# A two-layer decoder on one core: the seventh sample's pages go to the memory of z, x is restored earlier on GpSimd, the attention work is written in another order

## The chip, the core and the metric

The kernel runs on one core of a Trainium2 chip. TensorE (PE) multiplies matrices into PSUM banks, VectorE (DVE) and ScalarE (ACT) work on SBUF and PSUM, GpSimd (POOL) does a few elementwise steps and issues some transfers, and SyncE (SP) issues the loads. The engines wait for one another only through semaphores. The metric is the device time of one execution in microseconds; smaller is better.

## The reference, cut to what matters

Two layers work on 256 prompt tokens and on 8 samples with one new token each. All values are float32.

```python
def decoder_layer(x, pos, lp, past):
    x = layer_norm(ALPHA * x + 0.5 * swiglu(x, ...first ffn...), ...)
    y, st = token_mixing(x, pos, lp, past)
    x = layer_norm(ALPHA * x + y, ...)
    x = layer_norm(ALPHA * x + 0.5 * swiglu(x, ...second ffn...), ...)
    return x, st
```

`token_mixing` projects x with `w_in` and has three branches: A (dilated attention), B (attention over compressed blocks, over selected blocks, and over a window, mixed by gates) and C (a gated linear recurrence). Each branch is normalised by its root mean square, and the three together go through `w_out`. The prompt attends to itself. Each sample attends also to its caches: 1,024 positions of keys and values that lie in 8 pages named by a page table, 512 positions of the window, and a dilated selection of `cache_a`. The new keys and values are outputs as well, and so are the states of C.

## The kernel before, in words

Activations are kept transposed: 264 columns (256 prompt tokens and 8 samples) over 128 partitions. To keep float32 precision with a fast matmul, weights and x are split into a high and a low part, and each product is three matmuls (`product`, lines 882 to 884). `x_high` is a view over the memory of `z`; the tile `z` itself holds the sum before the next layer norm and is not written between the projection by `w_in` and the projection by `w_out`. There are 16 chunks of 128 output columns in the projection (`in_chunk`); the semaphore `proj_full` counts them, and the last one is the last reader of `x_high`, but for one step: GpSimd adds the two parts again to restore x (line 702), which the residual after `w_out` needs.

The attention of a layer begins while the last chunks are projected. Its order is written out by hand, as one list of calls for each of PE, ACT and DVE; an engine works through its own list and stops at the first call whose semaphore is not there yet. The names in the lists:

- `scores`, `mask`, `pair_exp`, `norm`, `turn`/`pair_turn`, `values`, `collect` are the steps of ten pairs of heads of the prompt, numbered 0 to 9; `block_scores`, `block_mask`, `block_norm`, `block_turn` are those of the compressed blocks.
- `row_tile(n)` turns a chunk back to token rows (lines 1185 and 2061).
- `key_tile(b, i)` turns keys of sample b's cache (line 1218); i = 0 and 1 are the pages, 2 is the window, 3 is `cache_a`. ACT writes the turned keys back over the cache (line 1699).
- `sample_start`, `sample_blocks`, `sample_gates`, `sample_scores`, `turn_keys`, `turn_own`, `sample_values`, `sample_out` with a second argument 0 or 1 work on samples 0 to 3 and 4 to 7. `sample_values(l, 0)` is the last reader of the caches 0 to 3 and raises `ring_used`.
- `group_stat`, `sample_stat`, `scale_group`, `scale_samples` are the normalisation of the branches. `project_c` (line 1146) multiplies C's part by `w_out` for the first four of eight output groups; `project` (line 1082) does the rest.

Eight caches of 2 MB each have six places: four in the tile `ring` and two slots of `weights`. Cache 6 takes the place of cache 0 and cache 7 that of cache 3. So SyncE loads caches 0 to 5, waits for `ring_used`, and then issues caches 6 and 7 and the first part of `w_out`. A cache is 8 page transfers of 128 KB (line 523; for samples 3 to 7 SyncE loads the page number from the table ahead of each, line 514), one transfer for the window (line 527) and three for `cache_a` (lines 531 to 534). All transfers of a cache raise one semaphore, and every `key_tile` of it waits for all of them.

At the start x is transposed chunk by chunk, and DVE copies each chunk from PSUM twice (x at line 1813, its rounded form `x_high` at line 1814) and makes the low part (line 1809). At the end PE turns x back, DVE copies six pieces to `stage` (line 2556), and GpSimd stores the output with two transfers for each half (lines 709 and 710).

Of the kernel before, what the change touches and what calls it, by code (L numbers as in the profile page):

```python
# [44 lines left out]
ROW_ORDER = (BSV, BSK, BWV, BWK, BCV, AK0, AK0 + 1, BCK, AV1, AV0)  # L45
SQUARE_ORDER, STAT_ORDER, STD_ORDER = (1, 2, 0, 3, 4, 5), (2, 1, 0, 3, 4, 5), (1, 0)
# [82 lines left out]
def build(nc, x_prompt, x_sample, cache_a_kv, cache_bc_kv, cache_bs_kv, cache_bw_kv, state_c_h, state_c_conv,  # L129
# [6 lines left out]
    with ctx:  # L136
# [123 lines left out]

        def ring_keys(b, i):

            if i < 3:
                return cache_of(b)[:, i * 1024:(i + 1) * 1024].rearrange("p (t n) -> p t n", t=4)[:, :, 0:P]
            return cache_of(b)[:, 3072:4096].rearrange("p (t n) -> p t n", t=2)[:, :, 0:2 * P]
# [82 lines left out]
        kv_in = {home: sem(f"kv_in_{home}") for home in sorted(set(HOME))}  # L348
        ring_used = sem("ring_used")
# [137 lines left out]
        def _(sp):  # L487
# [28 lines left out]
            def load_cache(l, b, parts=range(4)):  # L516

                to, landed_kv = cache_of(b), kv_in[HOME[b]]
                for part in parts:
                    if part < 2:  # L520
                        for p in range(part * 4, part * 4 + 4):
                            page = page_of(b * PAGES + p)
                            sp.dma_start(to[:, p * 256:(p + 1) * 256],  # L523
# [62 lines left out]
            for l in range(DEPTH):  # L586
# [45 lines left out]
                ffn(l, 1, WOUT_USE + 2)  # L632


        @block.gpsimd
        def _(pool):
# [36 lines left out]
            for l in range(DEPTH):  # L673
# [27 lines left out]
                pool.wait_ge(proj_full, (l + 1) * CHUNKS)  # L701
                nc.gpsimd.tensor_tensor(x[:, :, :], x_high[:, :, :].bitcast(F32), mix_x_low[:, :, :].bitcast(F32), ALU.add)\
                    .then_inc(x_restored, 1)
                subtract_mean(3 * l + 1)
                subtract_mean(3 * l + 2)
            for half in range(2):
                col = slice(half * 512, (half + 1) * 512)
                pool.wait_ge(stage_ready, 3 * (half + 1))
                pool.dma_start(y_prompt[0].rearrange("(t p) d -> p t d", p=P)[:, :, col], stage[:, 0:TT, col]).then_inc(y_stored, 16)
                pool.dma_start(y_sample.rearrange("b s d -> (b s) d")[:, col], stage[0:DEC, TT, col]).then_inc(y_stored, 16)  # L710
            pool.wait_ge(rows_stored, 16 * 8 * DEPTH)
            pool.wait_ge(states_stored, 16 * 4 * DEPTH)
            pool.wait_ge(y_stored, 64)
# [3 lines left out]
        def _(pe):  # L717
# [194 lines left out]
            def mix(l):  # L912
# [18 lines left out]
                for n in range(FIRST_PART):  # L931
# [27 lines left out]
                    if n == 11:  # L959
# [4 lines left out]
                              (unturned_ready, l * CHUNKS + CHUNKS - 1), (unturned_ready, l * CHUNKS + CHUNKS)]  # L964
                swap_halves(l, 11)
# [809 lines left out]
        def _(dve):  # L1775
# [11 lines left out]
            def free_v(ins):  # L1787
                ins.then_inc(v_free, 1)
# [850 lines left out]
```

## Time and profile before

| | |
|---|---|
| median of 3 runs | 1344.39 us (1340.19 to 1345.36) |
| profiled execution, its own time | 1345.55 us |
| its span, from the first to the last instruction | 1343.8 us |
| mean granted TensorE clock | 0.956 |
| busy time of PE, DVE, ACT, POOL | 1230.4, 833.8, 553.6, 115.1 us |

The profiled execution is 1.16 us above the median of the runs. Times of rows are microseconds from the start of the span; layer 0 has its attention at about 314 to 437 us, layer 1 at about 960 to 1085 us. The granted clock is a share of full speed: 1.00 is 2.4 GHz and 0.50 is 1.2 GHz. A row of the timeline has a start, a duration, the engine, the line, the operation, its operands and a count; in brackets stands how long the engine had been idle, and what ended the wait.

### The profile page before, as it was taken

What the parts mean: (1) busy time and instruction counts of PE and PEld (TensorE: products, weight loads), DVE (VectorE), ACT (ScalarE), POOL (GpSimd) and SP (SyncE); (2) the same over time, 40 slices, a digit from 0 to 9 for tenths busy, and PEclk for the clock granted to TensorE, in tenths of its full rate; (3) what the DMA queues carried; (4) which work ended last, traced back from release to release, by engine and by line L of the source; (5) the groups of instructions that cost most, each with busy time, mean ns of one, the idle gap of its engine ahead of it and who ended that gap; (6) DMA issues with size and microseconds to landing.
All of it is one profiled execution on the core that took longest, in us unless ns stands there. A gap on an engine that the chain in (4) does not pass through costs nothing.

```text
span 1343.8 us, 25293 instructions
## 1 busy us (share of the span) xinstructions
PE 1230.4 (92%) x9962; PEld 1134.4 (84%) x9962; DVE 833.8 (62%) x1614; ACT 553.6 (41%) x846; POOL 115.1 (9%) x163
## 2 busy tenths in 40 slices
PE   6899999798888989999989999979977999999993
PEld 5899999697566889999989999979855678999992
DVE  3666665766656585655687665576665657655453
ACT  3323233553444353343463333355443526333331
POOL 9100000100200020000040000010020003000001
PEclk9999999899779999999999999989987999999997
DMA  8576656554263435546755666655443533554540
GB/s 273 194 233 204 213 173 214 188 187 138 94 188 89 161 130 171 168 129 188 231 183 177 226 226 184 195 189 191 149 142 101 153 125 133 180 172 146 151 128 33
DMA packets 256945, 226.84 MB, mean 169 GB/s; under 512 B 12692, under 2 KB 239106, under 8 KB 256706
## 3 DMA queue, kind: packets, MB, share of 16 engines
q1 hardware_dynamic: 252642, 220.79, 51.2%
q0 software_dynamic: 4192, 4.53, 1.1%
q8 instruction: 75, 1.23, 0.4%
q14 instruction: 36, 0.29, 0.1%
HBM read 221.42 MB, written 3.86 MB: 168 GB/s over the span
## 4 chain that ended last, share of the span: by engine, by line
PE 72%; DVE 10%; SPq 5%; ACT 5%; issue 3%; POOL 2%; DMA 1%; DVEq 0%; ACTq 0%; POOLq 0%
PE bank L882 20%; PE bank L884 19%; PE bank L883 19%; PE bank L751 7%; DVE w_low L1832 3%; SPq L514 2%; SPq L523 2%; PE bank L1218 2%; ACT x L1488 2%; ACT x_high L1490 1%; DMA ring<-in_cache_a_kv_dram 1%; POOL cmp_w L665 1%; PE bank L1268 1%; DVE rstd L1920 1%; PE bank L1082 1%
## 5 line engine op out<-in xcount | busy, mean ns | idle before, releaser
L882 PE MATMUL bank<-x_high,w_low 128*128 128x264 f32 x1568 | 458.0, 292 | 38.6 <-issue 19.1
L884 PE MATMUL bank<-x_high,w_high 128*128 128x264 f32 x1632 | 471.2, 289 | 0.0
L1832 DVE TENSOR_TENSOR w_low<-weights,w_high 128x2048 fp32r<-128x2048 f32 (+1 forms) x168 | 340.8, 2047 | 76.9 <-ACT w_high L1455 62.6
L883 PE MATMUL bank<-raw_high,w_high 128*128 128x264 f32 x1312 | 376.6, 287 | 0.0
L882 PEld LDWEIGHTS bank<-x_high,w_low 128*128 128x128 f32 x1568 | 301.2, 192 | 55.8 <-issue 37.7
L884 PEld LDWEIGHTS bank<-x_high,w_high 128*128 128x128 f32 x1632 | 311.6, 191 | 0.0
L883 PEld LDWEIGHTS bank<-raw_high,w_high 128*128 128x128 f32 x1312 | 250.0, 191 | 0.0
L882 PE MATMUL bank<-hidden_high,w_low 128*128 128x264 f32 x704 | 200.7, 285 | 0.0
L884 PE MATMUL bank<-hidden_high,w_high 128*128 128x264 f32 x704 | 199.6, 284 | 0.0
L883 PE MATMUL bank<-hidden_low,w_high 128*128 128x264 f32 x704 | 199.1, 283 | 0.0
L1519 ACT ACTIVATE w_high<-weights 128x2048 fp32r<-128x2048 f32 (+1 forms) x76 | 141.0, 1855 | 25.6 <-DMA weights<-in_ffn_wu_dram 23.1
L1525 ACT ACTIVATE shared<-bank 128x264 f32<-128x264 f32 x76 | 29.8, 392 | 278.5 <-PE bank L884 275.0
L1455 ACT ACTIVATE w_high<-weights 128x1408 fp32r<-128x1408 f32 (+1 forms) x92 | 141.5, 1576 | 0.2 <-DMA weights<-in_ffn_wd_dram 0.2
L671 POOL TENSOR_TENSOR z<-z,mean_sb 128x264 f32<-128x264 f32 x45 | 48.0, 1100 | 997.4 <-DVE mean_sb L1912 997.4
L882 PEld LDWEIGHTS bank<-hidden_high,w_low 128*128 128x128 f32 x704 | 132.2, 188 | 0.6 <-issue 0.6
L884 PEld LDWEIGHTS bank<-hidden_high,w_high 128*128 128x128 f32 x704 | 132.5, 188 | 0.0
L883 PEld LDWEIGHTS bank<-hidden_low,w_high 128*128 128x128 f32 x704 | 132.3, 188 | 0.0
L1972 DVE TENSOR_TENSOR shared<-shared,bank 128x264 f32<-128x264 f32 x76 | 32.6, 429 | 156.6 <-PE bank L884 156.6
L883 PE MATMUL bank<-raw_low,w_high 128*128 128x264 f32 (+1 forms) x416 | 119.9, 288 | 0.0
L1465 ACT ACTIVATE ring<-z 128x264 f32<-128x264 f32 x48 | 20.4, 424 | 202.4 <-DVE z L1908 202.4
L883 PEld LDWEIGHTS bank<-raw_low,w_high 128*128 128x128 f32 x416 | 79.9, 192 | 0.5
L1908 DVE SCALAR_TENSOR_TENSOR z<-bank,x 128x264 f32<-128x264 f32 x48 | 20.6, 430 | 69.4 <-PE bank L884 61.1
(350 smaller groups left out, 1595.5 us busy)
## 6 DMA issues: line engine op xcount, KB each, us to landing
weights<-in_ffn_wg_dram SPq DMA_DIRECT2D x44, 1024.0 KB, 5.0
weights<-in_ffn_wu_dram SPq DMA_DIRECT2D x44, 1024.0 KB, 7.4
weights<-in_ffn_wd_dram SPq DMA_DIRECT2D x64, 704.0 KB, 5.9
bc_pages<-in_cache_bc_kv_dram SPq DMA_DIRECT2D x128, 128.0 KB, 2.6
weights<-in_w_in_dram SPq DMA_DIRECT2D x16, 1024.0 KB, 6.0
ring<-in_cache_bs_kv_dram SPq DMA_DIRECT2D x96, 128.0 KB, 2.1
ring<-in_cache_bw_kv_dram SPq DMA_DIRECT2D x12, 512.0 KB, 4.0
weights<-in_cache_bs_kv_dram SPq DMA_DIRECT2D x32, 128.0 KB, 2.2
```

What stands on the lines that cost most here:

```text
L514: return sp.value_load(pt_sb[0:1, at:at + 1], min_val=0, max_val=n_pool - 1)
L523: sp.dma_start(to[:, p * 256:(p + 1) * 256], cache_bs_kv[l, bass.ds(page, 1)].rearrange("o r a h d -> (o r) (a h d)"))\
L671: nc.gpsimd.tensor_tensor(z[:, c, :], z[:, c, :], mean_sb[:, :], ALU.subtract).then_inc(sub_done, 1)
L751: return mm(*a, skip_group_check=True, **k)
L882: mm(out, w_low, v_high, start=start, stop=False)
L883: mm(out, w_high, v_low, start=False, stop=False)
L884: return mm(out, w_high, v_high, start=False, stop=stop)
L1455: go(high(k, half), raw(k, half), ACT.Copy).then_inc(high_done, 1)
L1519: go(high(k, q), raw(k, q), ACT.Copy).then_inc(high_done, 1)
L1525: go(silu[:, q, :], banks[2 * q][:, 0:TOK], ACT.Silu).then_inc(silu_done, 1)
L1832: tt(low(k, half), raw(k, half), high(k, half).bitcast(F32), ALU.subtract).then_inc(low_done, 1)
L1972: tt(h, h, banks[2 * q + 1][:, 0:TOK], ALU.mult).then_inc(hidden_done, 1)
```

## The change

- The eight page transfers of sample 6 go to the memory of `z` (its first 2,048 of 2,112 columns). SyncE issues them right behind cache 5, after a wait for `x_restored`. Only the window and the `cache_a` parts of sample 6 still go to ring place 0 after `ring_used`. Two semaphores (`split_in`) tell the pages from the rest, and `key_tile` and `sample_values` read the pages from `z`.
- GpSimd restores x right after `proj_full`, ahead of its wait for all row tiles, where the row stores come first now.
- The lists of PE, ACT and DVE for the attention stand in another order.
- `project_c` is called four times, for one output group each, instead of once for four.
- At the start ACT copies x out of PSUM, and DVE makes `x_high` from x in SBUF.
- At the end SyncE stores the output in six transfers, one after each piece, instead of GpSimd in four.

```diff
+        SPLIT = 6
+        z_flat = z[:, :, :].rearrange("p c t -> p (c t)")
+        def cache_cols(b, a, e):
+            return z_flat[:, a:e] if b == SPLIT and e <= 2048 else cache_of(b)[:, a:e]
...
                 to, landed_kv = cache_of(b), kv_in[HOME[b]]
+                if b == SPLIT:
+                    landed_kv = split_in[0 if parts[0] < 2 else 1]
...
                 load_cache(l, 5)
+                sp.wait_ge(x_restored, l + 1)
+                load_cache(l, SPLIT, (0, 1))
                 sp.wait_ge(ring_used, 2 * l + 1)
-                load_cache(l, 6)
+                load_cache(l, SPLIT, (2, 3))
                 load_cache(l, 7)
...
+            for half in range(2):
+                col = slice(half * 512, (half + 1) * 512)
+                for t in range(3):
+                    sp.wait_ge(stage_ready, 3 * half + t + 1)
+                    dst = y_prompt[0, t * P:(t + 1) * P, col] if t < TT else y_sample[:, 0, col]
+                    sp.dma_start(dst, stage[0:rows_of(t)[0], t, col]).then_inc(y_stored, 16)
...
+                pool.wait_ge(proj_full, (l + 1) * CHUNKS)
+                nc.gpsimd.tensor_tensor(x[:, :, :], x_high[:, :, :].bitcast(F32), mix_x_low[:, :, :].bitcast(F32), ALU.add)\
+                    .then_inc(x_restored, 1)
                 pool.wait_ge(rows_ready, (l + 1) * ROWS)
...
-                project_c(l)
+                project_c(l, 2)
                 sample_out(l, 1)
+                project_c(l, 3)
                 sample_stat(l)
...
             def key_tile(l, b, i):
-                pe.wait_ge(kv_in[HOME[b]], 16 * 12 * (l * HOME.count(HOME[b]) + HOME[:b + 1].count(HOME[b])))
+                if b == SPLIT:
+                    pe.wait_ge(split_in[0 if i < 2 else 1], 16 * (8 if i < 2 else 4) * (l + 1))
+                else:
+                    pe.wait_ge(kv_in[HOME[b]], 16 * 12 * (l * homes.count(HOME[b]) + homes[:b + 1].count(HOME[b])))
...
+            for c in range(KC):
+                act.wait_ge(v_full, c + 1)
+                go(x[:, c, :], banks[c % 2][:, 0:TOK], ACT.Copy).then_inc(v_free, 1)
...
-                copy(x[:, c, :], ps[:, 0:TOK])
-                free_v(copy(x_high[:, c, :], ps[:, 0:TOK]))
+                dve.wait_ge(v_free, c + 1)
+                step(copy(x_high[:, c, :], x[:, c, :]))
+                low_x(c)
```

SyncE in layer 0, between cache 5 and cache 7 (page transfers are L523 before and L533 after; each has a TENSOR_LOAD of its page number ahead). Before, at the end of cache 5 and the start of cache 6:

```order
L527 DMA ring<-in_cache_bw_kv_dram 128x4x256
L531 DMA ring<-in_cache_a_kv_dram 128x512
L532 DMA ring<-in_cache_a_kv_dram 96x512
L534 DMA ring<-in_cache_a_kv_dram 32x512
L514 TENSOR_LOAD pt_sb [waits ring_used]
L514 ISA x2
L523 ISA
L523 DMA ring<-in_cache_bs_kv_dram 128x256
```

Now, from the last page of sample 6 to the first page of cache 7:

```order
L533 DMA z<-in_cache_bs_kv_dram 128x256
L537 DMA ring<-in_cache_bw_kv_dram 128x4x256 [waits ring_used]
L541 DMA ring<-in_cache_a_kv_dram 128x512
L542 DMA ring<-in_cache_a_kv_dram 96x512
L544 DMA ring<-in_cache_a_kv_dram 32x512
L522 TENSOR_LOAD pt_sb
L522 ISA x2
L533 ISA
L533 DMA ring<-in_cache_bs_kv_dram 128x256
```

Eight page transfers have moved from behind the wait for `ring_used` to ahead of it.

DVE in layer 0, at its first instruction that waits for the last projected chunk (`row_selector`, L2403 before and L2423 now). Before, the five steps of `sample_blocks(l, 0)` stand ahead of it:

```order
L2442 MEMSET shared 128x16 [waits vector_step]
L2443 TENSOR_SCALAR shared<-shared 128x14 [waits vector_step]
L2444 TENSOR_TENSOR shared<-shared,consts 128x14 [waits vector_step]
L2445 TENSOR_REDUCE shared<-shared 128x1 [waits vector_step]
L2446 TENSOR_SCALAR shared<-consts,shared 128x14 [waits vector_step]
L2403 COPY weights<-consts 8x256 [waits proj_full,vector_step]
```

Now they stand behind it, and `rope_sin` (L2072, L2075) behind them:

```order
L2423 COPY weights<-consts 8x256 [waits vector_step,proj_full]
L2458 TENSOR_REDUCE shared<-bank 128x16 [waits vector_step,v_full]
L2461 TENSOR_REDUCE shared<-shared 128x1 [waits v_free]
L2462 MEMSET shared 128x16 [waits vector_step]
L2463 TENSOR_SCALAR shared<-shared 128x14 [waits vector_step]
L2464 TENSOR_TENSOR shared<-shared,consts 128x14 [waits vector_step]
L2465 TENSOR_REDUCE shared<-shared 128x1 [waits vector_step]
L2466 TENSOR_SCALAR shared<-consts,shared 128x14 [waits vector_step]
L2072 TENSOR_TENSOR shared<-bank,consts 128x264 [waits swap_full,vector_step]
L2075 TENSOR_TENSOR shared<-shared 128x264 [waits cos_ready,swap_free]
```

So a TENSOR_TENSOR with two inputs in SBUF (L2444, now L2464) stands behind the same `proj_full` that starts GpSimd's restore of x.

PE at the end of layer 0's attention, behind the last matmul of `sample_values(l, 1)`. Before (`project_c` L1146, `sample_out` L1408, `sample_stat` L751, `project` L1082):

```order
L1146 MATMUL bank<-shared,weights 128x264 [waits a_free,landed0,c_scaled]
L1146 MATMUL bank<-shared,weights 128x264 x3
L1146 MATMUL bank<-shared,weights 128x264 [waits s_free]
L1146 MATMUL bank<-shared,weights 128x264
L1146 MATMUL bank<-shared,weights 128x264 [waits s_free]
L1146 MATMUL bank<-shared,weights 128x264
L1408 MATMUL bank<-consts,weights 128x128 [waits v_free,outs_ready]
L1408 MATMUL bank<-consts,weights 128x128 x2
L751 MATMUL bank<-shared,consts 128x8 [waits rms_sq]
```

Now (the same steps are L1163, L1428, L764):

```order
L1163 MATMUL bank<-shared,weights 128x264 [waits s_free,landed0,c_scaled]
L1163 MATMUL bank<-shared,weights 128x264
L1428 MATMUL bank<-consts,weights 128x128 [waits v_free,outs_ready]
L1428 MATMUL bank<-consts,weights 128x128 x2
L1163 MATMUL bank<-shared,weights 128x264 [waits s_free,landed0,c_scaled]
L1163 MATMUL bank<-shared,weights 128x264
L764 MATMUL bank<-shared,consts 128x8 [waits rms_sq]
```

Two of the four parts of `project_c` stand here, one on either side of `sample_out`; the other two have moved ahead of `sample_values(l, 1)`.

## Rows read from the trace of the kernel before

**Rows 1.** Windows of layer 0: busy time, instruction counts, granted clock, DMA share.

```profile
328.40:362.30 33.90, 25.25 (x193) 16.73 (x192) 21.89 (x80) 13.66 (x42) 9.44 (x9) 0.84 0.44 144
370.75:397.82 27.07, 21.41 (x184) 15.98 (x182) 15.20 (x75) 13.44 (x46) 0.00 (x0) 0.71 0.59 184
397.82:423.08 25.26, 23.62 (x217) 16.84 (x215) 16.71 (x62) 16.70 (x44) 0.00 (x0) 0.97 0.56 138
423.08:436.71 13.63, 10.71 (x151) 8.88 (x152) 8.36 (x24) 1.14 (x6) 0.00 (x0) 1.00 0.19 59
```

**Rows 2.** Windows of layer 1, columns PE, PEld, DVE, ACT, POOL, PEclk, DMA, GB/s.

```profile
1018.20:1045.92 27.72, 21.46 (x182) 16.02 (x183) 15.20 (x75) 13.44 (x46) 0.00 (x0) 0.73 0.57 181
1045.92:1071.33 25.41, 23.78 (x216) 16.83 (x215) 16.72 (x62) 16.71 (x44) 0.00 (x0) 0.96 0.54 136
```

**Rows 3.** Timeline of SyncE's queue, layer 0, end of cache 5, caches 6 and 7.

```profile
340.45 0.43 SPq L527 DMA_DIRECT2D ring<-in_cache_bw_kv_dram  x1
341.95 0.42 SPq L534 DMA_DIRECT2D ring<-in_cache_a_kv_dram  x1
371.53 8.04 SPq L523 DMA_DIRECT2D ring<-in_cache_bs_kv_dram  x8
381.42 0.33 SPq L534 DMA_DIRECT2D ring<-in_cache_a_kv_dram  x1
382.51 8.01 SPq L523 DMA_DIRECT2D ring<-in_cache_bs_kv_dram  x8
390.56 0.44 SPq L527 DMA_DIRECT2D ring<-in_cache_bw_kv_dram  x1
392.06 0.43 SPq L534 DMA_DIRECT2D ring<-in_cache_a_kv_dram  x1
```

**Rows 4.** Timeline of PE at the waits for caches, layer 0, then layer 1.

```profile
385.49 1.12 PE L1218 MATMUL bank<-consts,ring 128*128 128x128 f32 x4 [5.20 <-DMA ring<-in_cache_a_kv_dram]
...
992.24 0.66 PE L1218 MATMUL bank<-consts,ring 128*128 128x128 f32 x4 [2.70 <-DMA ring<-in_cache_a_kv_dram]
```

**Rows 5.** Windows right behind those two waits.

```profile
385.49:400.00 14.51, 14.05 (x105) 10.62 (x106) 8.50 (x38) 6.88 (x19) 0.00 (x0) 0.53 0.74 213
992.24:998.00 5.76, 5.76 (x41) 5.02 (x41) 2.04 (x8) 3.86 (x12) 0.00 (x0) 0.70 0.00 0
```

**Rows 6.** Windows: DVE's steps between 362.50 and 368.62 in layer 0.

```profile
362.50:368.62 6.12, 5.85 (x51) 3.55 (x53) 5.56 (x31) 2.50 (x10) 0.00 (x0) 0.51 0.01 3
```

**Rows 7.** Timeline of GpSimd and DVE while x is restored; then the same DVE line later.

```profile
356.57 4.30 POOL L702 TENSOR_TENSOR x<-x_high,raw_low 128x2112 f32<-128x2112 f32 x1
...
357.65 3.25 DVE L2363 TENSOR_TENSOR shared<-shared 128x4 f32<-128x4 f32 x1
...
365.90 0.16 DVE L2363 TENSOR_TENSOR shared<-shared 128x4 f32<-128x4 f32 x1
```

**Rows 8.** Timeline of PE and DVE at the end of layer 0's attention.

```profile
428.13 3.83 PE L1146 MATMUL bank<-shared,weights 128*128 128x264 f32 x16
429.29 0.41 DVE L2531 COPY weights<-bank 128x256 f32<-128x256 f32 x1
433.31 1.50 PE L751 MATMUL bank<-shared,consts 128*128 128x8 f32 x12 [1.02 <-ACT shared L1723]
436.71 5.48 PE L1082 MATMUL bank<-shared,weights 128*128 128x264 f32 x16 [1.90 <-DVEq L2308]
```

**Rows 9.** Waits in the first 45 us: engine, line, released by, total, times, longest.

```profile
DVE w_low L1832 <- DMA gate_bias<-in_b_gate_dram: 13.4, 1, 13.4
PE bank L882 <- DVE shared L1972: 4.1, 1, 4.1
```

**Rows 10.** Lines, all of the span: DVE's rounding of a chunk from SBUF.

```profile
L1974 DVE CAST hidden_high<-shared x76: 297/298/301, 37.3 to 1251.4; 128x264 fp32r<-128x264 f32 x52, 128x264 f32 x24
```

**Rows 11.** The chain that ended last, its final pieces: start, duration, what.

```profile
1329.95 0.69 DVE shared L2556
1331.74 0.52 POOL out_dram L710
```

**Rows 12.** DMA issues: count, KB each, median us to landing.

```profile
out_dram<-shared POOLq DMA_DIRECT2D x6, 256.0 KB, 2.7
out_dram<-shared POOLq DMA_DIRECT2D x4, 16.0 KB, 2.7
```

More of the change, by code:

```diff
@@ L348, in build @@
         kv_in = {home: sem(f"kv_in_{home}") for home in sorted(set(HOME))}
+        split_in = [sem(f"split_in{i}") for i in range(2)]
         ring_used = sem("ring_used")
@@ L1087, in _ @@
             keys_made, gates_made, block_tile = [0], [0], {}
+            homes = [None if b == SPLIT else HOME[b] for b in range(DEC)]
             def prompt_start(l):
@@ L1213, in key_tile @@
                     if i < 3:
-                        tile = src[:, (4 * i + j) * 256:(4 * i + j) * 256 + P]
+                        tile = cache_cols(b, (4 * i + j) * 256, (4 * i + j) * 256 + P)
                     else:
@@ L2158, in mix @@
+                mask(l, 2)
+                prompt_products(l)
+                norm(l, 0)
+                sample_gates(l, 0)
+                norm(l, 1)
                 norm_window(l, 0)
-                mask_blocks(l, 0, 0)
-                row_tile(l, 15)
+                norm(l, 2)
+                norm_blocks(l, 0)
+                mask(l, 3)
                 prompt_start(l)
-                mask(l, 0)
+                queries(l, 1)
                 turn_keys(l, 0, 2)
                 turn_a(l, 0)
-                mask_blocks(l, 0, 1)
@@ L2166, in mix @@
-                row_tile(l, 14)
-                mask(l, 1)
-                norm(l, 0)
-                norm_blocks(l, 0)
-                mask(l, 2)
+                block_mask(l, 0)
+                collect(l, 0)
+                norm(l, 3)
+                sample_start(l, 1)
                 turn_keys(l, 0, 0)
+                block_norm(l, 0)
                 turn_keys(l, 0, 1)
-                norm(l, 1)
                 turn_own(l, 0)
-                collect(l, 0)
-                block_mask(l, 0)
@@ L2177, in mix @@
-                mask(l, 3)
-                block_norm(l, 0)
-                norm(l, 2)
-                queries(l, 1)
-                norm(l, 3)
                 mask(l, 4)
+                sample_shares(l, 1)
+                mask(l, 5)
+                norm(l, 4)
                 sample_values(l, 0)
-                mask(l, 5)
+                block_mask(l, 1)
                 collect(l, 1)
-                norm(l, 4)
+                norm(l, 5)
+                sample_gates(l, 1)
+                mask(l, 6)
@@ L2187, in mix @@
+                sample_out(l, 0)
+                mask(l, 7)
                 collect(l, 2)
-                block_mask(l, 1)
-                mask(l, 6)
+                norm(l, 6)
                 collect(l, 3)
-                sample_out(l, 0)
+                collect(l, 4)
                 block_norm(l, 1)
-                collect(l, 4)
-                mask(l, 7)
-                sample_start(l, 1)
-                norm(l, 5)
-                sample_shares(l, 1)
-                norm(l, 6)
```

274 lines of the change are left out of this document (134 added, 140 removed).

## The prediction

> **What bounds the kernel now.** I read the chain that ended last first. Most of it is TensorE in the feed-forward stages, which the change doesn't touch. So I cut the attention of layer 0 into windows at four events of TensorE: the last projected chunk (328.4), the end of `sample_values(l, 0)`, which raises `ring_used` (370.75), the first key tile of cache 7 (397.82), the start of `sample_values(l, 1)` (423.08), and the start of `project` (436.71) [rows 1]. The reader is to see that no engine is busy throughout, and that TensorE's granted clock is lowest, 0.71, from `ring_used` to cache 7. Layer 1 looks the same, with 27.72 for 27.07 us there [rows 2].
>
> That window is set by SyncE. After `ring_used` it takes 0.78 us to its first issue, 8.04 us for eight pages of cache 6, and the last transfer, issued at 381.42 [rows 3], lets TensorE go on at 385.49, after 5.20 us without work [rows 4]. In the 14.51 us behind that wait the granted clock is 0.53, so nearly all at 1.2 GHz; behind the shorter wait for cache 5 in layer 1 (2.70 us) a window of 5.76 us has 0.70 [rows 4, 5]. A wait here is paid twice: once as idle time and again as slow matmuls.
>
> **Up to `ring_used`: taken as 0.5 us later.** Cache 4 and 5 load as before; the list no longer makes samples 0 to 3 wait for a key tile of cache 4. Against that, DVE gets steps in front of `turn_own(l, 0)` that it did behind it: `collect`, `block_mask`, one `mask`, `block_norm`, two `norm`, `queries`. They stand between 362.50 and 368.62, so 6.1 us [rows 6]; with `sample_start` some 6.5 us (an estimate). From 328.40 to 362.30 DVE is busy for 21.89 of 33.90 us [rows 1], so 12.0 us are waits or gaps between dependent steps. If all of these stay, `ring_used` comes 6.5 us later; if none does, 21.9 + 6.5 = 28.4 us, 5.5 us earlier. I take the middle, +0.5.
>
> Restoring x moves with its price. It takes GpSimd 4.30 us, and a DVE addition of 128x4 elements that met it took 3.25 us instead of 0.16 [rows 7]. It will now start at about 328.5, where L2464, a small addition with both inputs in SBUF, stands right behind the same wait; I expect 2 to 4 us of block there. TensorE has rows and key tiles of caches 3 and 4 to turn meanwhile, so I count the move as zero within the +0.5; without that cover it would be up to 4 us a layer.
>
> The Trainium skill ("SBUF — State Buffer", section "Who interferes with whom") says that a DVE instruction with two SBUF inputs and a GpSimd instruction that reads SBUF exclude each other for a whole instruction, and that the order of issue decides which one waits. By that rule the block moves and doesn't vanish; the 3.25 us agree.
>
> SyncE's own wait for `x_restored` should cost nothing: x is restored at about 333, and SyncE is busy with caches 4 and 5 until 342.4 [rows 3]. What it queues behind (pages of sample 6, then `ring_used`) has time: eight pages at 8.0 us end at about 351, well before 370.
>
> **From `ring_used` to cache 7's first key tile: 17.4 us.** What is left to issue: 0.78 to the first issue; the window and `cache_a` parts of sample 6, priced at cache 7's own, 390.56 to 392.49, 1.93; 0.76 to the next page (381.75 to 382.51); eight pages 8.01; then from 390.56 to the last issue at 392.06, 1.50; and landing, 385.49 - 381.42 = 4.07 [rows 3, 4]. That makes 17.05; with up to a microsecond more for landing behind `w_out`'s loads I take 17.4, against 27.07 and 27.72 [rows 1, 2]. The gain is 9.7 and 10.3 us.
>
> TensorE will not use all of it. Its work here is 21.41 us busy at a mean clock of 0.71, or 15.2 us at full clock [rows 1]. Pairs 4 and 5, two key tiles of cache 6 (each 1.12 at half clock [rows 4]), `sample_start` and a `block_turn` now come elsewhere, some 4 us, and `turn(6, 0)` comes in, 0.6: about 11.8 us (an estimate). With DVE's pace 13, so it stands still for about 4.4 us at cache 7. The stall moves from cache 6 to cache 7 and shrinks by a fifth.
>
> **From there to `sample_values(l, 1)`: 30.8 us.** Before it is 25.26 us, 1.5 us of it at half clock, so 24.5 at full clock [rows 1]. Half a `turn` goes (0.55), a `block_turn` comes (0.3), and two of four parts of `project_c`, at 3.83 / 2 = 1.9 us [rows 8], of which I let 0.5 fill gaps: 25.6. To this comes the slow clock after the new wait. Between the two known cases, 5.20 us of wait with 0.47 x 14.51 = 6.8 us lost and 2.70 us with 0.30 x 5.76 = 1.7 lost [rows 4, 5], a wait of 4.4 gives 5.2 us in proportion. Bounds: 0 and 6.8.
>
> **From there to `project`: 11.7 instead of 13.63 us.** Before, all of `project_c` (428.13 to 431.9) stands between `sample_values` and `sample_out`, though DVE has copied the sums at 429.70; later TensorE waits 1.02 and 1.90 us [rows 8]. Now `sample_out` follows the copies, and the last part of `project_c` covers the 1.02. That is 1.9 us less, no more than the two parts that went ahead: the split itself moves work into gaps and gains the 0.5 counted above.
>
> **Start: 0.** ACT copies x, and its own first split of weights waits behind that. DVE's copies are shorter from SBUF (0.30 us each [rows 10]) but wait for ACT. I bound the first matmul's shift by 1.5 us either way. It is covered: TensorE stands still for 4.1 us at about 33 to 37 us, because DVE waits 13.4 us for the small parameters that GpSimd issues [rows 9]. Only if those came 4 us earlier would the start count.
>
> The skill's same page and section let fp32 copies between SBUF tiles lock GpSimd out too, from writing transfer descriptors as well. By that rule, eight copies of 0.30 us during GpSimd's issues would put up to 2.4 us on the start and make the sum 2.4 us larger; no row before has such a copy at that time, so this can't be seen yet.
>
> **End: -1.0 us.** GpSimd issues its last store at 1331.74, 1.1 us after DVE's last piece at 1330.64 [rows 11]; with 2.7 us to landing [rows 12] that is 1334.4. SyncE should issue it at about 1330.8 and the last large piece at about 1330.0. At GpSimd's own landing time both are there by 1333.5. The rest of the span, 9.4 us to 1343.8, I leave as it is. Bounds: 0 and -2.
>
> **The sum.** Layer 0: 27.07 + 25.26 + 13.63 = 65.96 before; 0.5 + 17.4 + 30.8 + 11.7 = 60.4 now: -5.6. Layer 1, with 27.72 and 25.41 [rows 2]: -6.4. End: -1.0. Together -13.0, so 1345.55 - 13.0 = 1332.5 for an execution like the profiled one. That one lies 1.2 us above the median; I give 1331.
>
> **Rivals.**
> - *The clock holds.* If the wait at cache 7 is short, because DVE paces TensorE anyway, or doesn't lower the clock, 5.2 us a layer come back: 1331 - 10 = 1321. For it: other stretches with small gaps keep 0.97 to 1.00 [rows 1]. Against: both waits of this size did lower it [rows 5].
> - *Given back.* The wait for cache 7 costs 6.8 us of clock, and DVE's longer list delays `ring_used` by some 4 us more than I take: 1331 + 2 x (1.6 + 4) = 1342. For it: DVE's waits are mostly for results of other engines, and a denser list doesn't remove these.
> - *Slower.* DVE's list holds up both layers: the restore of x blocks L2464 for its full 4.3 us, and the masks, and with them TensorE's banks, start late; DVE also has 6.5 us more to do. With all waits kept, `ring_used` is 6.5 + 4.3 = 10.8 us later, and with 6.8 us of lost clock a layer costs 10.3 + 1.6 more than in the sum: 1331 + 24 = 1355. From a delay of about 6.5 us a layer beyond the sum nothing is gained. Against: TensorE no longer waits for cache 4.
> - *The change doesn't do what it says* can't be excluded for the stores alone: if the 9.4 us behind the last landing depend on the queue, the end is off by a few microseconds either way.
>
> **Chances.** Forecast, 1324 to 1337.5: 0.47. Clock holds: 0.15. Given back: 0.26. Slower: 0.12. Half a per cent is 6.7 us, about what a measurement of this kernel can tell from no change. So faster 0.62, same 0.26, slower 0.12. The range 1318 to 1345 leaves out the best of the second case and the last case with some of the third; the forecast's own range is 1324 to 1337.5.
>
> **What would show it.** Right: pages into `z` issued by about 351 in layer 0, no wait at cache 6's key tiles, a wait of 3 to 6 us at cache 7's first, 17 to 18 us after `ring_used`; the long DVE step beside GpSimd's addition at about 330; `sample_out` within 2 us of `sample_values`. Wrong: `ring_used` after 377 in layer 0, or a wait at cache 5 or at `z`'s pages that is longer than 3 us and drops the clock before `ring_used`.

## The result, and the profile after

The changed kernel takes 1324.54 us in the median (1323.41 to 1326.0), the kernel before, run beside it, 1343.91 us (1340.19 to 1345.36). The ratio is 0.9856, with a 95% interval of 0.9842 to 0.9869: 19.4 us less, where 13 were predicted; the time lies 0.5 us above the lower end of the forecast's range. The profiled execution takes 1323.41 us and its span 1321.6, which is 22.2 us less than the profiled span of before.

The first four rows are windows of layer 0 at the events of [rows 1], with the same columns; the other two are the two middle windows of layer 1 and answer to [rows 2].

```profile
328.48:368.35 39.87, 31.82 (x386) 22.35 (x385) 32.04 (x141) 22.36 (x75) 9.47 (x9) 0.96 0.47 150
368.35:385.95 17.60, 12.57 (x119) 9.73 (x116) 13.07 (x57) 7.90 (x24) 0.00 (x0) 0.93 0.65 203
385.95:415.47 29.52, 26.98 (x220) 18.86 (x220) 14.84 (x56) 17.01 (x44) 0.00 (x0) 0.93 0.55 130
415.47:427.12 11.65, 9.15 (x143) 7.18 (x144) 8.36 (x24) 0.76 (x4) 0.00 (x0) 1.00 0.20 60
...
1005.93:1023.77 17.84, 12.57 (x120) 9.73 (x116) 13.07 (x57) 7.90 (x24) 0.00 (x0) 0.95 0.65 206
1023.77:1053.49 29.72, 27.18 (x219) 18.90 (x220) 14.84 (x55) 17.02 (x44) 0.00 (x0) 0.92 0.51 126
```

The reader can lay these beside the steps of the prediction:

| stretch | layer 0 before | predicted | layer 0 after | layer 1 before, after |
|---|---|---|---|---|
| last chunk to `ring_used` | 42.35 | 42.85 | 39.87 | 43.60, 41.65 |
| to cache 7's first key tile | 27.07 | 17.4 | 17.60 | 27.72, 17.84 |
| to `sample_values(l, 1)` | 25.26 | 30.8 | 29.52 | 25.41, 29.72 |
| to `project` | 13.63 | 11.7 | 11.65 | 13.63, 11.66 |
| sum | 108.31 | 102.75 | 98.64 | 110.36, 100.87 |

Layer 0 gains 9.7 us and layer 1 9.5. From `project` of layer 1 (1084.96 before, 1065.15 after) to the end of the span it is 258.8 before and 256.4 after, so the end gives 2.4. Between the two layers it gives 0.7, and the start nothing: the stretch behind the last chunk of layer 0 begins at 328.40 and 328.48.

SyncE's queue in layer 0 answers to [rows 3]:

```profile
342.35 0.43 SPq L544 DMA_DIRECT2D ring<-in_cache_a_kv_dram  x1
343.54 9.93 SPq L533 DMA_DIRECT2D z<-in_cache_bs_kv_dram  x8
368.48 0.39 SPq L537 DMA_DIRECT2D ring<-in_cache_bw_kv_dram  x1
370.24 0.33 SPq L544 DMA_DIRECT2D ring<-in_cache_a_kv_dram  x1
371.34 8.52 SPq L533 DMA_DIRECT2D ring<-in_cache_bs_kv_dram  x8
...
381.39 0.43 SPq L544 DMA_DIRECT2D ring<-in_cache_a_kv_dram  x1
```

The eight pages of sample 6 are issued by 353.5, 15 us ahead of `ring_used`. Behind it the last transfer of cache 7 goes out at 381.39 instead of 392.06. The timeline of PE in layer 0, which answers to [rows 4], shows where the stall stands now, and the window behind it answers to [rows 5]; the last two rows are a wait for cache 5 in layer 1 and the window behind that:

```profile
347.35 0.87 PE L1238 MATMUL bank<-consts,ring 128*128 128x128 f32 x6 [1.73 <-DMA ring<-in_cache_a_kv_dram]
375.00 1.09 PE L1238 MATMUL bank<-consts,ring 128*128 128x128 f32 x8
385.95 1.11 PE L1238 MATMUL bank<-consts,ring 128*128 128x128 f32 x4 [5.03 <-DMA ring<-in_cache_a_kv_dram]
395.54 0.63 PE L1288 MATMUL bank<-consts,bc_pages 128*128 128x128 f32 x4 [2.17 <-ACT ring L1719]
...
385.95:390.50 4.55, 4.55 (x28) 3.82 (x28) 1.48 (x8) 0.98 (x2) 0.00 (x0) 0.52 1.06 232
...
985.17 1.12 PE L1238 MATMUL bank<-consts,ring 128*128 128x128 f32 x4 [3.75 <-DMA ring<-in_cache_a_kv_dram]
985.17:990.00 4.83, 4.83 (x22) 4.48 (x23) 4.12 (x13) 2.25 (x9) 0.00 (x0) 0.50 0.68 231
```

Cache 6's key tiles (375.00) wait for nothing. At cache 7 TensorE stands still for 5.03 us; the clock is at 1.2 GHz for about 4.5 us behind that, where it was there for most of 14.5 us before. A wait of 2.17 us for ScalarE is new. For cache 5 TensorE waits 1.73 us in layer 0 and 3.75 in layer 1, where the clock falls to 1.2 GHz ahead of `ring_used`.

GpSimd's addition and the block of DVE, which answer to [rows 7], with PE's wait:

```profile
328.72 4.40 POOL L710 TENSOR_TENSOR x<-x_high,raw_low 128x2112 f32<-128x2112 f32 x1 [20.27 <-PE bank L897]
...
329.83 3.33 DVE L2463 TENSOR_SCALAR shared<-shared 128x14 f32<-128x14 f32 x1
...
334.45 0.71 PE L764 MATMUL bank<-shared 64*128 64x128 f32 x8 [3.22 <-DVE shared L2072]
```

The block has moved as predicted, to the instruction ahead of L2464, but TensorE does stand still for it. The tail of the attention answers to [rows 8], and the last pieces of the span to [rows 11]:

```profile
414.38 1.06 PE L1163 MATMUL bank<-shared,weights 128*128 128x264 f32 x4
420.52 1.16 PE L1163 MATMUL bank<-shared,weights 128*128 128x264 f32 x4
422.15 0.55 PE L1428 MATMUL bank<-consts,weights 128*128 128x128 f32 x3 [0.47 <-DVEq L2553]
422.54 1.06 PE L1163 MATMUL bank<-shared,weights 128*128 128x264 f32 x4
423.71 1.50 PE L764 MATMUL bank<-shared,consts 128*128 128x8 f32 x12
427.12 1.34 PE L1098 MATMUL bank<-shared,weights 128*128 128x264 f32 x4 [1.90 <-DVEq L2328]
...
1310.34 0.68 DVE shared L2576
1311.10 0.30 SPq L650 DMA_DIRECT2D out_dram<-shared  x1
```

The 1.02 us wait ahead of `sample_stat` is gone, and the last store is issued 0.1 us behind DVE's last copy. What follows the stores can be read from GpSimd's queue: the end of its wait for all of them (L713 before, L726 now), and its last instruction of some length, a DRAIN. Before, then now:

```profile
L713 POOLq EVENT_SEMAPHORE  x1: 43/43/43, 1334.4 to 1334.4; - x1
L136 POOLq DRAIN  x1: 8884/8884/8884, 1334.7 to 1334.7; - x1
...
L726 POOLq EVENT_SEMAPHORE  x1: 43/43/43, 1312.6 to 1312.6; - x1
L136 POOLq DRAIN  x1: 8557/8557/8557, 1312.8 to 1312.8; - x1
```

### The profile page after: what moved, and what is told of

Same layout as the page of the kernel before. It is cut to its first block, busy times and chain, and to the rows that moved or that the text cites. A ratio compares the mean times of both kernels' runs of the same rounds, so it can differ in the third digit from the quotient of the medians.

```text
span 1321.6 us, 25301 instructions
## 1 busy us (share of the span) xinstructions
PE 1214.8 (92%) x9962; PEld 1124.0 (85%) x9962; DVE 831.8 (63%) x1606; ACT 556.3 (42%) x854; POOL 112.8 (9%) x159
## 3 DMA queue, kind: packets, MB, share of 16 engines
HBM read 221.42 MB, written 3.86 MB: 170 GB/s over the span
## 4 chain that ended last, share of the span: by engine, by line
PE 72%; DVE 11%; ACT 5%; SPq 4%; issue 3%; POOL 2%; DMA 2%; DVEq 0%; POOLq 0%
PE bank L895 20%; PE bank L897 20%; PE bank L896 20%; PE bank L764 7%; DVE w_low L1852 3%; ACT x L1508 2%; SPq L522 2%; SPq L533 2%; PE bank L1238 2%; DMA ring<-in_cache_a_kv_dram 2%; ACT x_high L1510 1%; POOL cmp_w L683 1%; PE bank L1288 1%; DVE rstd L1940 1%; PE bank L1098 1%
## 5 line engine op out<-in xcount | busy, mean ns | idle before, releaser
L1852 DVE TENSOR_TENSOR w_low<-weights,w_high 128x2048 fp32r<-128x2048 f32 (+1 forms) x168 | 340.9, 2048 | 77.2 <-ACT w_high L1475 63.6
```

The source lines that it names most:

```text
L1852: tt(low(k, half), raw(k, half), high(k, half).bitcast(F32), ALU.subtract).then_inc(low_done, 1)
```

## The experiments

Each kernel was timed in three rounds or more against the kernel before; the ratio stands with its 95% interval. The kernels were timed in groups, each beside its own runs of the kernel before (medians of 1343.1 to 1344.2 us), so where two kernels of different groups are compared, the difference of their ratios, in us, stands beside that of the medians. "Old lists" means the three hand-written lists and the order tables of the kernel before.

### One part alone: x restored early

```diff
+                pool.wait_ge(proj_full, (l + 1) * CHUNKS)
+                nc.gpsimd.tensor_tensor(x[:, :, :], ..., ALU.add).then_inc(x_restored, 1)
                 pool.wait_ge(rows_ready, (l + 1) * ROWS)
...
-                pool.wait_ge(proj_full, (l + 1) * CHUNKS)
-                nc.gpsimd.tensor_tensor(x[:, :, :], ..., ALU.add).then_inc(x_restored, 1)
                 subtract_mean(3 * l + 1)
```

> The kernel before, with one part of the change: GpSimd restores x ahead of the row stores. Theory 1 (block and clock): the 4.30 us addition on GpSimd held DVE up at 357.65 us, TensorE ran dry behind it, and sample_values ran at 1.2 GHz (7.67 us instead of 5.1). Without the block there ring_used comes 2 to 6 us earlier a layer, so 1332 to 1340 us in all. Theory 2 (order): the new lists brought ring_used forward, and the block costs the same wherever it falls: within 1.5 us of before, 1342 to 1345 us. Either way the window from ring_used to cache 7 stays at 27 us.

Measured: 1337.42 us, ratio 0.9944 (0.9923 to 0.9965), inside the range of theory 1. The timelines of DVE and PE in layer 0:

```profile
330.00 4.42 DVE L2403 COPY weights<-consts 8x256 f32<-8x256 f32 x1 [3.31 <-PE bank L884]
...
334.51 0.59 PE L1335 MATMUL bank<-shared,weights 8*128 8x24 f32 x2 [3.86 <-issue]
```

The block falls on another instruction: a copy that takes 0.28 us in the kernel before now takes 4.42, and TensorE stands still for 3.86 us, until the copy's end (the profile names no releaser; the matmul starts 0.09 us behind it). What it saves is the slow clock behind the old place: `sample_values(l, 0)` takes 5.1 us instead of 7.7 (366.28 to 371.41; 363.08 to 370.76 before). `ring_used` comes 0.7 us earlier after the last chunk in layer 0 and 3.9 in layer 1; only the second is in theory 1's 2 to 6. The copy has one input. The Trainium skill ("SBUF — State Buffer", section "Who interferes with whom") says that on VectorE a copy or a scalar operation can also take the port that it shares with GpSimd, and then one of the two waits for the other's whole instruction; the 4.42 us here and the 3.33 us at L2463 agree.

### The early pages in the old order

To the kernel above this adds the part of the change that loads pages (`cache_cols`, `split_in`, the waits of `key_tile`, and the lines here), and nothing else:

```diff
+                sp.wait_ge(x_restored, l + 1)
+                load_cache(l, SPLIT, (0, 1))
                 sp.wait_ge(ring_used, 2 * l + 1)
-                load_cache(l, 6)
+                load_cache(l, SPLIT, (2, 3))
                 load_cache(l, 7)
```

> The kernel before, with x restored early and sample 6's pages loaded into z's memory ahead of ring_used, in the old order of the lists. Theory 1 (the SyncE chain alone): cache 7's first key tile follows ring_used by 17.6 instead of 27 us, TensorE waits some 2.5 us there, about 1.5 us of it are lost again to the slow clock: 8 us less a layer than with the early restoring alone, so 16 us less in all. Theory 2 (the order is needed to use it): in the old order TensorE's and DVE's own work fills most of the 27 us, and the gain is at most 4 us a layer, 8 in all.

Measured: 1323.36 us, ratio 0.9845 (0.9829 to 0.9861), 14 us below the kernel above and level with the whole change. Its windows in layer 0, from the last chunk to `ring_used` and on to `sample_values(l, 1)`:

```profile
329.71:371.28 41.57, 32.52 (x314) 21.83 (x312) 28.19 (x111) 16.15 (x52) 9.45 (x9) 0.79 0.45 143
371.28:414.91 43.63, 40.78 (x396) 29.66 (x396) 32.19 (x138) 29.91 (x90) 0.00 (x0) 0.96 0.60 170
...
389.44 0.90 PE L1234 MATMUL bank<-consts,ring 128*128 128x128 f32 x3
```

Theory 2, that the new order is needed to use the pages, falls. The second window takes 43.63 us, against 52.3 before and 47.1 in the changed kernel (17.60 + 29.52). TensorE is busy for 40.78 of it, reaches cache 7 18.2 us after `ring_used` (the last row, a timeline of PE), and doesn't wait there at all.

### The pages late in the new order

```diff
                 sp.wait_ge(x_restored, l + 1)
-                load_cache(l, SPLIT, (0, 1))
                 sp.wait_ge(ring_used, 2 * l + 1)
+                load_cache(l, SPLIT, (0, 1))
                 load_cache(l, SPLIT, (2, 3))
...
```

The lists of TensorE and ScalarE are changed in one point as well: their `key_tile(l, 6, 0)` and `key_tile(l, 6, 1)` move to just ahead of `key_tile(l, 6, 2)`.

> The changed kernel with sample 6's pages (still to z's memory) issued behind ring_used, and its first two key tiles moved behind sample_values(l, 0) on TensorE and ScalarE. Theory 1 (chain): the 27 us from ring_used to cache 7 come back, 9.5 us a layer, and up to 1 us of it is regained behind: 1341 to 1344 us. Theory 2 (order): the lists carry the gain, less than 4 us a layer are lost: under 1333 us.

Measured: 1341.12 us, ratio 0.9983 (0.9968 to 0.9998): theory 1. Without the early pages the change is worth 2 or 3 us. Three waits follow one another on PE:

```profile
377.94 1.97 PE L1238 MATMUL bank<-consts,z 128*128 128x128 f32 x8 [3.96 <-DMA z<-in_cache_bs_kv_dram]
382.16 1.97 PE L1238 MATMUL bank<-consts,ring 128*128 128x128 f32 x8 [2.25 <-DMA ring<-in_cache_a_kv_dram]
...
393.29 0.66 PE L1238 MATMUL bank<-consts,ring 128*128 128x128 f32 x4 [1.79 <-DMA ring<-in_cache_a_kv_dram]
```

### x restored late in the new order

```diff
-                pool.wait_ge(proj_full, (l + 1) * CHUNKS)
-                nc.gpsimd.tensor_tensor(x[:, :, :], ..., ALU.add).then_inc(x_restored, 1)
                 pool.wait_ge(rows_ready, (l + 1) * ROWS)
                 ...
+                pool.wait_ge(proj_full, (l + 1) * CHUNKS)
+                nc.gpsimd.tensor_tensor(x[:, :, :], ..., ALU.add).then_inc(x_restored, 1)
                 subtract_mean(3 * l + 1)
```

> The changed kernel with x restored behind the row stores, as in the kernel before. These end at about 347 us in layer 0, so x is restored by about 352 and the eight pages are issued by about 362, still ahead of ring_used at 368. Theory 1 (block and clock): DVE is held up 3 to 4 us among the masks, ring_used comes 2 to 5 us later a layer: 1328 to 1335 us. Theory 2 (place indifferent): the 3.3 us block at 329.8, for which TensorE stood still 3.22 us, vanishes and an equal one comes: 1323 to 1327 us.

Measured: 1326.38 us, ratio 0.9878 (0.9857 to 0.9898), which overlaps the changed kernel's. That is theory 2, but not for its reason: the 3.22 us at 331 to 334 do vanish, and no other wait for DVE comes. TensorE stands still for cache 5 instead, once and for long:

```profile
347.94 1.33 PE L1238 MATMUL bank<-consts,ring 128*128 128x128 f32 x5 [8.30 <-DMA ring<-in_cache_a_kv_dram]
```

In the changed kernel this wait is 1.73 us. The loads of cache 5 are what hides the early restoring there. Layer 1 shows the same, with 8.76 us for 3.75.

### x restored in eight pieces

```diff
-                nc.gpsimd.tensor_tensor(x[:, :, :], ...).then_inc(x_restored, 1)
+                for c in range(KC):
+                    one = nc.gpsimd.tensor_tensor(x[:, c, :], ...)
+                    if c == KC - 1:
+                        one.then_inc(x_restored, 1)
```

> The changed kernel with x restored in eight pieces instead of one instruction of 4.40 us. Theory 1 (the block lasts as long as one instruction of GpSimd): DVE is held up for at most 0.7 us at a time, and TensorE's 3.22 us without work at 331 to 334 us shrinks to about 1. Theory 2 (the block lasts as long as GpSimd has such work): DVE stays held up for 3 us or more in all. In both the wait for cache 5 (1.7 us now, its last transfer issued at 342.35) grows by what the first wait loses, so the total stays within 2 us of 1324.5.

Measured: 1328.04 us, ratio 0.989 (0.9872 to 0.9908). The mechanism is theory 1, the total is missed by 1.5 us. Timelines of GpSimd, DVE and PE, and a window behind the wait, of this kernel; under them the same window of the changed kernel:

```profile
328.82 5.59 POOL L711 TENSOR_TENSOR x<-x_high,raw_low 128x264 f32<-128x264 f32 x8 [20.27 <-PE bank L899]
329.92 0.40 DVE L2465 TENSOR_SCALAR shared<-shared 128x14 f32<-128x14 f32 x1
349.76 1.54 PE L1240 MATMUL bank<-consts,ring 128*128 128x128 f32 x6 [7.87 <-DMA ring<-in_cache_a_kv_dram]
350.00:356.00 6.00, 6.00 (x32) 5.32 (x31) 0.12 (x1) 1.79 (x3) 0.00 (x0) 0.51 0.41 120
```

```profile
350.00:356.00 6.00, 3.57 (x30) 2.90 (x31) 5.34 (x25) 4.40 (x14) 0.00 (x0) 1.00 0.44 137
```

DVE's step takes 0.40 us instead of 3.33, so the block ends with each GpSimd instruction. But here one wait of 7.87 us is dearer than two of 3.22 and 1.73: TensorE runs at 1.2 GHz for six microseconds behind it, where the changed kernel has 1.00, and `ring_used` comes 2 us later in both layers. Not all of this is shown to be the pieces' doing: the wait for cache 5 also ends later, at 349.76 instead of 347.35 us in layer 0 and, counted from the last chunk, 1.1 us later in layer 1, and in layer 1 the changed kernel's own wait of 3.75 us lowers its clock too. Why cache 5 came later stays open; with both ends undone and x restored in one instruction its wait ends at 349.28.

### Both ends undone

x is copied by DVE from PSUM, and y is stored by GpSimd, both as before.

> The changed kernel with both ends undone: x copied from PSUM by VectorE as before, and y stored by GpSimd in four pieces. Theory 1 (only the stores count): the span behind DVE's last copy grows from 10.6 to about 13.2 us, the start stays within 0.7 us: 1326 to 1328 us. Theory 2 (the start gains too): the last projected chunk of layer 0 also comes later, by 1 to 2 us.

Measured: 1328.06 us, ratio 0.988 (0.9859 to 0.9901). DVE's last copy ends at 1316.37 and the span at 1329.6, 13.2 us later: theory 1. At the start the first matmul comes at 19.26 us instead of 19.93, and the stretch behind the last chunk begins at 327.6 instead of 328.5, but kernels with one and the same start differ by up to 2.7 us at this point (327.1 to 329.7), so theory 2 has nothing for it.

### The C products in parts in the old order

To the early pages in the old order:

```diff
+                project_c(l, 0)
                 values(l, 9)
                 ...
+                project_c(l, 1)
                 sample_values(l, 1)
-                project_c(l)
+                project_c(l, 2)
                 sample_out(l, 1)
+                project_c(l, 3)
```

> The kernel before with the early pages (and x restored early), and with the C products in four parts, the first ahead of values(l, 9), the second ahead of sample_values(l, 1), the last behind sample_out(l, 1). Theory 1 (the split pays by itself): sample_values(l, 1) to project takes 11.66 us as in the changed kernel instead of 13.63, the parts that go ahead cost under 0.5 us in the stretch before, so 3 to 4 us less than with the early pages alone: about 1320 us. Theory 2 (the split only works in the new order): TensorE is busy for 40.8 of 43.6 us in the stretch before, the two parts lengthen it by their 2.1 us, and the total stays at 1322 to 1324 us.

Measured: 1318.06 us, ratio 0.9822 (0.9799 to 0.9844), 5.3 us below the early pages alone by the medians and 3 by the ratios: theory 1. `sample_values(l, 1)` to `project` takes 11.38 us in both layers instead of 13.63. The stretch ahead of it is 43.6 us in layer 0 as before, and 44.8 in layer 1 (43.6).

### Page numbers read ahead

```diff
+                for at in range(7 * PAGES, 8 * PAGES):
+                    held[at] = sp.value_load(pt_sb[0:1, at:at + 1], ...)
                 sp.wait_ge(ring_used, 2 * l + 1)
                 load_cache(l, SPLIT, (2, 3))
                 load_cache(l, 7)
...
```

> The changed kernel with the eight page numbers of cache 7 read into registers ahead of the wait for ring_used, so that SyncE's eight issues behind it no longer read them one by one (8.5 us for eight). Theory 1 (SyncE's chain sets cache 7, and TensorE waits for nothing else): the eight issues take some 4 us, cache 7's first key tile follows ring_used by 13.2 to 14 us instead of 17.6, the 5.0 us wait shrinks to about 1, the clock stays up, and 4 to 6 us a layer are gained: 1312 to 1317 us. Theory 2 (DVE and ScalarE pace TensorE there): the time goes into the next waits for ScalarE (2.2 us now) and DVE, and 1 us a layer or less is gained: 1322 to 1325 us.

Measured: 1315.31 us, ratio 0.9805 (0.9781 to 0.9829), 9.2 us below the changed kernel (7 by the ratios): theory 1. Timelines of SyncE and PE and a window of layer 0:

```profile
371.42 4.11 SPq L533 DMA_DIRECT2D ring<-in_cache_bs_kv_dram  x8
384.46 0.66 PE L1242 MATMUL bank<-consts,ring 128*128 128x128 f32 x4 [2.69 <-DMA ring<-in_cache_a_kv_dram]
384.46:392.00 7.54, 5.10 (x45) 3.76 (x45) 3.75 (x20) 5.44 (x17) 0.00 (x0) 1.00 1.06 243
```

Eight issues take 4.11 us instead of 8.52. Seven reads lie between them, and one of the eight issues of the changed kernel took 0.84 us where the others take 0.33 to 0.36; by the row of the kernel before, 8.01 us [rows 3], a page number read from SBUF costs SyncE (8.01 - 4.11) / 7 = 0.56 us. The wait falls to 2.69 us (1.26 in layer 1), and in this window the clock stays up. From `ring_used` to `sample_values(l, 1)` it is 42.7 us instead of 47.1.

### Caches 4 and 5 too, and the pieces again

The numbers of caches 4 and 5 are read ahead of their waits in the same way; the second kernel also restores x in eight pieces.

> The changed kernel with the page numbers of caches 4, 5 and 7 read into registers ahead of the waits that stand before their loads. Theory 1 (before ring_used the loads of cache 5 set the pace, and hide the block of VectorE by GpSimd): the last transfer of cache 5, now issued at 342.35 us, is issued some 7 us earlier, the wait for cache 5 (1.7 and 3.8 us in the changed kernel, 3.0 and 3.1 with cache 7's numbers held) vanishes, and the 3.22 us behind VectorE's block stay: 2 to 3 us a layer less than with cache 7's numbers held alone (1315), so 1309 to 1312 us. Theory 2 (VectorE's chain of masks sets ring_used anyway): within 1.5 us of 1315.

> The same with x restored in eight pieces. Theory 1 (the pieces brought nothing because cache 5 was the next bound): with cache 5's numbers held they are worth 1 to 3 us a layer against the whole addition: 2 to 6 us below the kernel beside it. Theory 2 (the pieces cost by themselves, 5.6 us of GpSimd work that slows VectorE's small steps): the time is 2 to 4 us above it, as it was in the changed kernel.

Measured: 1314.47 us, ratio 0.9766 (0.9738 to 0.9794), and 1306.09 us, ratio 0.9717 (0.969 to 0.9743). In the first kernel the wait for cache 5 is gone, as theory 1 has it, but `ring_used` comes 40.0 and 39.9 us after the last chunk, where it was 39.9 and 41.7 in the changed kernel and 40.9 and 40.3 with cache 7's numbers alone: at most 1 us earlier than in the latter. The 3.2 us behind DVE's block stay, and TensorE waits for DVE and ScalarE instead of cache 5:

```profile
347.33 0.61 PE L772 MATMUL bank<-consts,shared 128*128 128x4 f32 x4 [0.45 <-DVEq L2280]
350.93 0.75 PE L1296 MATMUL bank<-consts,bc_pages 128*128 128x128 f32 x4 [2.41 <-ACT ring L1727]
```

So theory 2 is nearer for that kernel by the profile and the median; by the ratios it is 5 us below the kernel with cache 7's numbers alone, which would be theory 1, but the intervals overlap, so the times don't decide. In the second the pieces, which cost 3.5 us in the changed kernel, bring 8.4 by the medians (the intervals just touch): theory 1, and more than its 2 to 6 us. Both of its layers take 35.96 us to `ring_used`; the windows of layer 0:

```profile
327.32:363.28 35.96, 32.06 (x386) 23.23 (x384) 29.42 (x141) 22.29 (x75) 10.65 (x16) 0.95 0.45 147
363.28:406.06 42.78, 38.88 (x334) 27.21 (x335) 27.91 (x112) 24.91 (x68) 0.00 (x0) 0.96 0.63 173
```

### The old order with the pieces and SyncE's stores

The kernel with the C products in parts, x in eight pieces, y stored by SyncE.

> The old order with early pages, C products in parts, x restored in pieces and y stored by SyncE. In this order TensorE waits neither for cache 5 nor for cache 7, but 3.9 us at 334 us, where VectorE stands blocked. Theory 1 (the pieces pay where no load waits behind them): 1 to 3 us a layer and 2.4 us for the stores below 1318: 1310 to 1314 us. Theory 2 (the pieces cost by themselves): 1315 to 1318 us.

Measured: 1312.52 us, ratio 0.976 (0.974 to 0.978), in the range of theory 1. The old lists have no wait for cache 5 in which the block could hide, and `ring_used` comes 37.7 and 35.4 us after the last chunk. But that the pieces bring this is not shown. The next kernel differs from this one only in having x restored by one instruction and in the changed start, and its median is level, 1312.71 us; its ratio is 3 us higher, with overlapping intervals, and its `ring_used` comes 38.9 and 38.1 us after the last chunk.

### Everything but the order

> The changed kernel with everything but the order: its three lists of the attention and its four order tables are those of before (the C products in parts stand as near as the old list lets them). Theory 1 (the order of the change costs time at this pace of the loads, since TensorE reaches cache 7 too early): 1318.1 less 2.5 for the stores, plus 0.7 for the start, 1315 to 1318 us, 7 to 9 us below the changed kernel. Theory 2 (the order is neutral, and the difference to the changed kernel is scatter between chips): 1321 to 1326 us.

Measured: 1312.71 us, ratio 0.9783 (0.9767 to 0.9799), 11.8 us below the changed kernel (10 by the ratios, whose intervals lie apart): theory 1, and by more than it says. The kernel before took 1343.19 us beside it and 1343.91 beside the changed kernel, so the chips differ by too little for theory 2. The windows of layer 0, at the same events as the table above, with its second and third stretch in one, and PE at cache 7:

```profile
328.38:367.25 38.87, 29.91 (x314) 20.23 (x312) 28.43 (x111) 16.16 (x52) 9.44 (x9) 0.87 0.49 153
367.25:411.31 44.06, 40.94 (x404) 30.01 (x404) 32.47 (x139) 30.14 (x90) 0.00 (x0) 1.00 0.61 168
411.31:422.69 11.38, 9.19 (x145) 7.21 (x144) 8.09 (x24) 0.81 (x5) 0.00 (x0) 1.00 0.22 72
...
385.49 0.98 PE L1239 MATMUL bank<-consts,ring 128*128 128x128 f32 x7 [0.75 <-DMA ring<-in_cache_a_kv_dram]
```

The new lists have 386 matmuls ahead of `ring_used`, the old ones 314, and the new ones are not there sooner (39.87 against 38.87 us). Behind it the old lists have 404 matmuls, which take 44.06 us at full clock with TensorE busy for 40.94; the new ones have 339 and take 47.12. The work that was moved ahead of `ring_used` is missing while cache 7 is loaded.

## Why the prediction was right, and where it wasn't

The time lies in the range, 0.5 us inside its lower end, and the direction is right; the gain was 6 us larger than forecast in the medians and 9 in the spans. By its steps:

- **Up to `ring_used`, +0.5 us a layer.** Measured -2.5 and -2.0, inside the bounds; this term was mis-sized by the most. The part that failed is the cover: TensorE did not have rows and key tiles enough to bridge DVE's block, it stood still for 3.22 us. What covered it was the wait for cache 5, which shrinks from 8.30 us (x restored late) to 1.73. In layer 1 one of the prediction's signs of being wrong came all the same, a wait for cache 5 of more than 3 us that lowers the clock (3.75 us, then 0.50 over 4.83 us); `ring_used` was still 2.0 us earlier there than before. How much of the gain is the order's and how much the restoring's stays open: four kernels with the same old lists and x restored early in one instruction have 36.8 to 41.6 us in this stretch, so single profiles can't tell 2 us here.
- **To cache 7, 17.4 us.** Measured 17.60 and 17.84; the wait of 4.4 us is 5.03 and 5.27. The sum of SyncE's chain came out, its terms less so: the first issue comes 0.13 us after `ring_used` and not 0.78, since the first thing to issue is now the window, which needs no page number; against that the eight pages take 8.52 us for 8.01, and landing 4.56 for 4.07 (385.95 - 381.39). That these cancel is luck. What the prediction drew from the sum was wrong: it took the stall at cache 7 as the price of the early pages ("TensorE will not use all of it"). In the old order the wait there is 0 to 0.75 us. The stall is the price of the new order.
- **To `sample_values(l, 1)`, 30.8 us.** Measured 29.5 and 29.7. The slow clock cost 2.2 us (0.48 x 4.55), not 5.2; a wait of 2.17 us for ScalarE, which the prediction did not have, took back much of that. The interpolation over the length of the wait failed: 5.20 us before and 5.03 us here were followed by 14.5 us at 0.53 and 4.55 us at 0.52.
- **To `project`, 11.7 us.** Measured 11.65 and 11.66. In the old lists the same split gains 2.25 us, in layer 0 with nothing lost ahead of it.
- **Start, 0.** Measured 0.08 us at the last chunk. The first matmul comes 0.86 us later, and the standstill for the small parameters is 3.2 instead of 4.1 us, so the cover held. GpSimd's issues beside DVE's eight copies (10.27 to 16.04 us) lose little: from its issue at 10.12 to the one at 16.81 it is 6.69 us, where the same stretch took 6.50 before, and the longest of them takes 0.66 us for 0.54 (6.65 to 6.80 in six more kernels with this start, 6.51 in one). So of the 2.4 us that the prediction worked out from the Trainium skill's rule ("SBUF — State Buffer", "Who interferes with whom") for descriptor writing, 0.19 show.
- **End, -1.0 us.** Measured -2.4. The earlier issue came as priced: 0.1 us behind DVE's last copy instead of 1.1. The step that failed is the landing, for which the prediction took GpSimd's 2.7 us: GpSimd's wait for the stores ends 1.5 us after SyncE's last issue (1311.10 to 1312.6), and 2.7 after its own before (1331.74 to 1334.4). The 9.4 us behind the landing, which were left as they were, nearly stayed: 9.0 us, of which GpSimd's DRAIN is 8.56 (8.88 before).

Of the rivals, "the clock holds" came half true: the clock fell, but returned after 4.55 us. "Given back" and "slower" did not happen as told, yet the new order does give back some 4 us in layer 0 and 8 in layer 1 (98.64 and 100.87 us against 94.31 and 92.66 with the old lists), hidden in the sum by what the pages, the split and the stores bring. The change as a whole is faster because of these three; by the runs its order costs 11.8 us (10 by the ratios), not far from the 14 that the pages bring in the old order.

## What to carry to other kernels

A load that comes earlier should first be tried with the order of work as it is: an order that reaches the next load sooner turns the gain into a new wait. When a wait vanishes, ask which wait was hidden in it; the same edit (x in pieces) cost 3.5 us ahead of a late load and brought 8.4 once that load came early; with the old lists the medians show nothing for it. Address numbers that a queue reads between its issues are on the path too, and can be read while the queue waits: the fastest kernel here, 1306 us, is the change with the numbers of three caches read ahead and x restored in pieces. It has the new order; no kernel here has the old lists with the numbers read ahead, so which order is better then is not shown.

## What was not expected of the hardware

- Waits of nearly the same length had very different slow stretches behind them: 5.20 us was followed by 14.5 us at a mean clock of 0.53, 5.03 us by 4.55 us at 0.52, 7.87 us by six microseconds at 0.51, and 2.69 us by none, where 2.70 us before had 0.70 over 5.76 us.
- VectorE's block beside GpSimd's addition met a copy with one input (4.42 us instead of 0.28), and it ended with the single GpSimd instruction: with pieces of 0.7 us (5.59 / 8) the first small step took 0.40 us instead of 3.33.
- Reading a page number costs SyncE 0.56 us an issue ((8.01 - 4.11) / 7). The Trainium skill ("DMA: Bandwidth & Descriptors", section "Latency and other measured facts") gives about 0.6 us as the floor for such a load, which nearly agrees.
- The span ends 10.5 us behind SyncE's last store (1311.10) and 12.1 us behind GpSimd's (1331.74). Of the difference 1.2 us is the landing; most of the rest of either tail is one DRAIN of GpSimd, of 8.56 and 8.88 us.
